# Pooling products of two groups in column halves, and an in-projection block that computes only the columns read for context tiles

## The diff under test

For context tiles the second in-projection block is computed and copied only in the columns 0 to 447 in the first layer (without the swapped rotary copy) and 160 to 447 in the second (without the query latent too). The window means of two groups go to the two halves of the partitions of one PSUM bank, with the matmuls of the two groups alternating; the output products of the first pair of groups move ahead of the Hyena products, those of the second pair stay behind them; each pair waits for both of its `dT` copies. Two PSUM banks fewer are handed out in each layer, so the later jobs get other banks.

```diff
--- before.py
+++ after.py
@@ -440,6 +440,10 @@
 
         def span(streams):
             return slice(256 * streams[0], 512)
+
+        def block_columns(l, b, t):
+
+            return (160 if l else 0, HB - ROPE) if b and t < 2 else (0, HB)
 
 
         @blk.tensor
@@ -620,9 +624,10 @@
                         for t in ts:
                             if l and t < 2:
                                 eng.wait_ge(dve_done, after(f"hT 1 1 {4 * half + 3} 0"))
+                            c0, c1 = block_columns(l, b, t)
                             for k in range(4):
-                                kk, s = 4 * half + k, slice(HB * k, HB * k + HB)
-                                i = split3(os[t][:, 0:HB], hT_hi[:, kk, P * t:P * t + P], hT_lo[:, kk, P * t:P * t + P],
+                                kk, s = 4 * half + k, slice(HB * k + c0, HB * k + c1)
+                                i = split3(os[t][:, c0:c1], hT_hi[:, kk, P * t:P * t + P], hT_lo[:, kk, P * t:P * t + P],
                                            hi[:, s], lo[:, s], kk == 0, kk == 7)
                             if half:
                                 i.then_inc(pe_done, 1)
@@ -635,6 +640,18 @@
                         if l == 0:
                             for n in ((5, 6), (7,), (8, 9), (10,))[2 * b + half]:
                                 filters(0, n)
+
+            def pooled(l, streams, pair):
+
+                sp = span(streams)
+                o = bank(f"yp {l} {pair}")
+                for j in range(2):
+                    eng.wait_ge(act_done, after(f"dT {l} {2 * pair + j}"))
+                for j in range(2):
+                    i = mm(o[GROUP * j:GROUP * j + GROUP, sp], pwts[0:GROUP, 2 * pair + j, :], dT[0:GROUP, j, sp],
+                           start=True, stop=True)
+                i.then_inc(pe_done, 1)
+                did(f"yp {l} {pair}")
 
             def shift_rows():
 
@@ -674,14 +691,18 @@
                 eng.wait_ge(*loaded[f"pool {l}"])
                 for t in tiles_of(streams):
                     eng.wait_ge(act_done, after(f"Bs {l} 0 {t}"))
-                for g in range(4):
-                    o = bank(f"d {l} {g}")
+                for pair in range(2):
+                    o = bank(f"d {l} {pair}")
                     for s in streams:
                         for t in range(2):
-                            i = mm(o[0:GROUP, 256 * s:256 * s + 256], Bm[:, 2 * s + t, GROUP * g:GROUP * g + GROUP],
-                                   pm[:, g, t, :], start=t == 0, stop=t == 1)
+                            for j in range(2):
+                                g = 2 * pair + j
+                                i = mm(o[GROUP * j:GROUP * j + GROUP, 256 * s:256 * s + 256],
+                                       Bm[:, 2 * s + t, GROUP * g:GROUP * g + GROUP], pm[:, g, t, :],
+                                       start=t == 0, stop=t == 1)
                     i.then_inc(pe_done, 1)
-                    did(f"d {l} {g}")
+                    did(f"d {l} {pair}")
+                pooled(l, streams, 0)
                 eng.wait_ge(dve_done, after(f"Y {l}"))
                 for ct in range(2):
                     o = bank(f"y {l} {ct}")
@@ -692,18 +713,6 @@
                             i = mm(o[:, 256 * s:256 * s + 256], Ys[:, ft, a], IS[:, ft, :], start=False, stop=ft == 1)
                     i.then_inc(pe_done, 1)
                     did(f"y {l} {ct}")
-
-            def pooling(l, streams):
-                sp = span(streams)
-                for pair in range(2):
-                    o = bank(f"yp {l} {pair}")
-                    for j in range(2):
-                        g = 2 * pair + j
-                        eng.wait_ge(act_done, after(f"dT {l} {g}"))
-                        i = mm(o[GROUP * j:GROUP * j + GROUP, sp], pwts[0:GROUP, g, :], dT[0:GROUP, g % 2, sp],
-                               start=True, stop=True)
-                        i.then_inc(pe_done, 1)
-                        did(f"yp {l} {pair}", f"yp {l} {pair} {j}")
 
             def values(l, t):
 
@@ -1109,7 +1118,7 @@
                     state["next"] = 0
                 project_in(l, streams)
                 hyena(l, streams)
-                pooling(l, streams)
+                pooled(l, streams, 1)
                 latents(l, streams)
                 attention(l, streams)
                 project_out(l, streams)
@@ -1292,7 +1301,8 @@
                     for t in own_tiles(l, b):
                         eng.wait_ge(pe_done, after(f"B {l} {b} {t}"))
                         o = bank_of(f"B {l} {b} {t}")
-                        nc.scalar.copy(Bm[:, t, HB * b:HB * b + HB], o[:, 0:HB]).then_inc(act_done, 1)
+                        c0, c1 = block_columns(l, b, t)
+                        nc.scalar.copy(Bm[:, t, HB * b + c0:HB * b + c1], o[:, c0:c1]).then_inc(act_done, 1)
                         did(f"Bs {l} {b} {t}", f"read B {l} {b} {t}")
                 if l == 0:
                     filters(0, 10)
@@ -1322,12 +1332,13 @@
             def pooling(l, streams):
                 sp = span(streams)
                 for g in range(4):
-                    eng.wait_ge(pe_done, after(f"d {l} {g}"))
-                    o = bank_of(f"d {l} {g}")
-                    if g >= 2:
-                        eng.wait_ge(pe_done, after(f"yp {l} {(g - 2) // 2} {g % 2}"))
-                    nc.scalar.copy(dT[0:GROUP, g % 2, sp], o[0:GROUP, sp]).then_inc(act_done, 1)
-                    did(f"dT {l} {g}", f"read d {l} {g}")
+                    eng.wait_ge(pe_done, after(f"d {l} {g // 2}"))
+                    o = bank_of(f"d {l} {g // 2}")
+                    if g == 2:
+                        eng.wait_ge(pe_done, after(f"yp {l} 0"))
+                    at = GROUP * (g % 2)
+                    nc.scalar.copy(dT[0:GROUP, g % 2, sp], o[at:at + GROUP, sp]).then_inc(act_done, 1)
+                    did(f"dT {l} {g}", f"read d {l} {g // 2}")
                 for pair in range(2):
                     eng.wait_ge(pe_done, after(f"yp {l} {pair}"))
                     o = bank_of(f"yp {l} {pair}")
```

## The program it belongs to

```python
hl = modulate(rmsnorm(xl, norm1_g[l]), mod_l[0], mod_l[1])
hc = modulate(rmsnorm(xc, norm1_g[l]), mod_c[0], mod_c[1])
# columns: Hyena 768, pooling 256, query latent 384, key/value latent 256, rotary key 32
hy_l, pool_l, cq_l, ckv_l, kpe_l = jnp.split(hl @ w_in[l], IN_SPLITS, axis=-1)
hy_c, pool_c, cq_c, ckv_c, kpe_c = jnp.split(hc @ w_in[l], IN_SPLITS, axis=-1)
k_c, v_c = mla_kv(ckv_c, kpe_c, kv_norm_g[l], w_ukv[l], None)      # no rotation for context
k_l, v_l = mla_kv(ckv_l, kpe_l, kv_norm_g[l], w_ukv[l], rope)
...
def pool_mix(p, pool_w, pool_scale):          # 4 groups of 64 channels, windows 2, 4, 8, 16
    ...
        mean = (cg[:, hi] - cg[:, lo]) / (hi - lo).astype(F32)[None, :, None]
        parts.append(mean - p32[..., sl])
    d = jnp.stack(parts, axis=2)
    y = jnp.einsum('blgc,gcd->blgd', d, pool_w.astype(F32)).reshape(B, L, POOL_WIDTH)
    return (y * pool_scale.astype(F32)).astype(p.dtype)
```

## Where the time went without the edit

| | |
|---|---|
| median of 3 executions | 1589.02 us (1587.99 to 1589.08) |
| the profiled execution, span | 1588.7 us |
| TensorE busy | 1531.8 us, 96% of the span |
| VectorE busy | 658.9 us, 41% |
| ScalarE busy | 374.6 us, 24% |
| DMA, mean over the span | 257 GB/s |
| chain that ended last | TensorE 86%, VectorE 7%, ScalarE 3%, issue 2%, DMA 2% |

### One profiled run, no edit

One profiled execution on the slowest core, in us unless ns is written; L12 is line 12 of the kernel. 1 busy time (PEld: TensorE's weight loads), 2 busy tenths in 40 slices (PEclk: granted clock), 3 DMA queues, 4 the chain that ended last, 5 costly groups with the idle time before them and its releaser, 6 DMA issues.

```text
span 1588.7 us, 29586 instructions
## 1 busy us (share of the span) xinstructions
PE 1531.8 (96%) x12992; PEld 946.5 (60%) x12992; DVE 658.9 (41%) x1446; ACT 374.6 (24%) x665; POOL 37.0 (2%) x66
## 2 busy tenths in 40 slices
PE   5999999999999999999899999999999999999996
PEld 2786567887788887887568353444444443534443
DVE  2945384878887766585464110111100200101023
ACT  3422564432222222243474100000000000000001
POOL 1000000000000000000000000000000000000010
PEclk8999999999999999999999999999999999999998
DMA  9223631434436563333225999999999999999992
GB/s 386 100 102 127 240 133 51 167 137 181 159 133 233 197 232 140 123 103 106 73 67 216 385 369 420 370 420 384 421 386 407 400 403 417 369 420 380 421 418 99
DMA packets 60263, 408.93 MB, mean 257 GB/s; under 512 B 7214, under 2 KB 7246, under 8 KB 19168
## 3 DMA queue, kind: packets, MB, share of 16 engines
q1 hardware_dynamic: 56016, 387.47, 61.9%
q0 software_dynamic: 4112, 19.49, 3.3%
HBM read 403.13 MB, written 3.81 MB: 256 GB/s over the span
## 4 chain that ended last, share of the span: by engine, by line
PE 86%; DVE 7%; ACT 3%; issue 2%; DMA 2%; SPq 0%; DVEq 0%; ACTq 0%
PE PS L1035 29%; PE PS L1058 14%; PE PS L470 10%; PE PS L472 9%; PE PS L471 9%; PE PS L767 2%; DVE w_lo L1670 2%; PE PS L789 2%; DMA arena<-in_ada 2%; DVE XT L2040 1%; PE PS L814 1%; PE PS L480 1%; PE PS L801 1%; PE PS L667 1%; DVE arena L1683 1%
## 5 line engine op out<-in xcount | busy, mean ns | idle before, releaser
L2366 DVE TENSOR_TENSOR arena<-PS,arena 128x256 f32<-128x256 f32 (+1 forms) x72 | 28.3, 393 | 592.3 <-ACT arena L1564 521.6
L470 PE MATMUL PS<-hT_hi,w_hi 128*128 128x512 f32 (+1 forms) x576 | 215.2, 374 | 2.7 <-DVE hT_lo L1818 1.4
L472 PE MATMUL PS<-hT_hi,w_lo 128*128 128x512 f32 (+1 forms) x576 | 212.9, 370 | 0.0
L471 PE MATMUL PS<-hT_lo,w_hi 128*128 128x512 f32 (+1 forms) x576 | 212.8, 369 | 0.0
L1564 ACT ACTIVATE arena<-PS 128x256 f32<-128x256 f32 (+1 forms) x72 | 26.4, 367 | 522.5 <-PE PS L1035 509.3
L1670 DVE TENSOR_TENSOR w_lo<-raw,w_hi 128x2048 fp32r<-128x2048 f32 (+1 forms) x54 | 122.4, 2266 | 21.4 <-ACT w_hi L1166 21.2
L1058 PE MATMUL PS<-wide,XT 128*32 128x256 f32 x2304 | 127.7, 379 | 0.0
L470 PEld LDWEIGHTS PS<-hT_hi,w_hi 128*128 128x128 f32 x576 | 109.0, 189 | 24.7 <-DVE hT_lo L1818 3.2
L472 PEld LDWEIGHTS PS<-hT_hi,w_lo 128*128 128x128 f32 x576 | 109.1, 189 | 18.4
L471 PEld LDWEIGHTS PS<-hT_lo,w_hi 128*128 128x128 f32 x576 | 109.1, 189 | 17.8
L1166 ACT CAST w_hi<-raw 128x2048 fp32r<-128x2048 f32 (+1 forms) x54 | 102.2, 1893 | 58.8 <-PE PS L472 51.0
(11 more groups left out here) (325 smaller groups left out, 1917.3 us busy)
## 6 DMA issues: line engine op xcount, KB each, us to landing
wide<-in_moe_gu SPq DMA_DIRECT2D x51, 1024.0 KB, 10.5
wide<-in_moe_d SPq DMA_DIRECT2D x48, 1024.0 KB, 9.6
arena<-in_moe_gu SPq DMA_DIRECT2D x39, 1024.0 KB, 9.9
raw<-in_moe_gu SPq DMA_DIRECT2D x38, 1024.0 KB, 9.5
raw<-in_ffn SPq DMA_DIRECT2D x33, 1024.0 KB, 4.9
raw<-in_dot SPq DMA_DIRECT2D x28, 1024.0 KB, 4.9
raw<-in_moe_d SPq DMA_DIRECT2D x21, 1024.0 KB, 9.7
wide<-in_moe_last SPq DMA_DIRECT2D x26, 768.0 KB, 6.4
```

The source lines that it names most:

```text
L470: mm(out, s_hi, m_hi, start=start, stop=False)
L471: mm(out, s_hi, m_lo, start=False, stop=False)
L472: return mm(out, s_lo, m_hi, start=False, stop=stop)
L2366: v.tensor_tensor(hh[:, part % 2, 0:w], PS[:, t, 0:w], sg[:, part % 2, 0:w], ALU.mult).then_inc(x_h, 1)
```

## On the chip

Faster: a run takes 0.76% less time than it did.

The changed kernel takes 1577.31 us (median of 5, 1575.14 to 1578.38) against 1589.02 us (median of 5, 1587.57 to 1590.39): ratio 0.9924, 95% interval 0.9912 to 0.9936.

The account below looks back on a forecast made before the run. It took TensorE, waiting on short ScalarE and VectorE chains, to set the order; 3.8 us (first layer) plus 4.9 (second) made 8.7, less a little for unseen waits: 1580.6 us, range 1577.6 to 1584.8.

Parts of the forecast that it names:

- the third query-latent transpose: Behind pooling: its bank is now the first pair's, freed late by VectorE; a new wait, given no size.
- the tail behind the second layer's pooling: Second layer, behind the Hyena products: with one pair of output products and its evictions already done, about 1.8 us less.
- Two groups on column halves side by side: Pooling's window means: should run like attention's value products, 16 in 1.88 us instead of 3.60; first layer 7.12 to 3.8.
- First layer: Three terms: columns 0.6 us, pooling ahead of the Hyena products 1.6, tail behind them 1.6; together 3.8 us less.
- the tail: Stretch behind the Hyena products up to the modulation turn: 1.6 us less in the first layer, about 1.8 in the second.
- Second layer, pooling: Two terms: about 1.0 us saved up to the Hyena products and about 1.8 us behind them.
- first term: Second layer, up to the Hyena products: window means take off 1.7 us, of which about 1 us survives.
- Second layer, columns: Last half of the in-projection block: 24 context-tile matmuls shrink from 480 to 288 columns, 2.1 us less.
- the same cut in the first half of the block: Second layer, granule before the last: its shrinking gains nothing, because that wait ends with the weight split.

Follow-up runs that it names:

- all columns: The changed kernel with all 480 columns computed for context tiles too, so the pooling part of the change alone; 1579.80 us, ratio 0.9950 to the kernel before.

## Afterwards

### Why the prediction had the direction right and the size too small

**The main cause.** The change gained 11.7 us where 8.4 were forecast. Of the 13.6 us that its stages lost in the profiled executions the largest single part, 6.7 us, is neither the pooling (5.5) nor the columns (1.4) but a side effect. With two PSUM banks fewer handed out per layer, the second layer's second value product left bank 0, which the first query product takes. Before, that query product waited 3.64 us until ScalarE had copied the values, the last of its copies there, and then ran at a granted clock of 0.50 over the next 4.9 us, so that the 48 query instructions took 13.64 us. After, there is no wait and they take 10.52 us. With the old bank numbers put back into the changed kernel for the second layer, the wait (3.40 us) and a lower clock return, and the ratio to the kernel before goes from 0.9924 to 0.9964: 0.40% or 6.4 us, give or take some 3, of which about 0.4 us is a longer wait at the query latents. With the value product alone moved to another bank in the kernel before, the time falls from 1587.54 to 1582.30 us (ratio 0.9971, 0.9961 to 0.9982).

So what the forecast described is worth less than it said: with the old bank numbers the changed kernel gains 0.36%, 5.7 us. That 8.4 came within 3.3 us of the measured 11.7 is in part luck, as an effect that it did not have made up for terms that came out smaller: by the stages they give 6.9 us where it summed 8.7.

**The step that failed.** The forecast followed the new bank numbers to one job only, the third query-latent transpose, and named the wait that it gained, without a size of its own. That wait came: 1.46 us in the first layer, 0.67 in the second, for VectorE to read the first pooled pair. It did not follow them to the queries, and so put at nothing the wait that went away there (3.64 us) and the low clock behind it (3.1 us). Moreover it took what the tail behind the second layer's pooling loses, 1.8 us, to be the last thing between pooling and queries, while the chain there ran through ScalarE's key and value copies and ended in that bank.

**Two groups on column halves side by side: right.** The window means were to take as long per product as the attention's value products on two halves: 3.8 us in the first layer and 1.9 in the second, for 7.12 and 3.60. They took 3.67 and 1.88. The page "TensorEngine Tiling (Array Packing)" of the Trainium skill, section "Theoretical Speedup", gives up to twice the speed where a dimension is 64 or less; the trace agrees, with 1.94 and 1.91 for products with 64 output partitions each.

**First layer: right.** 3.8 us were forecast. The columns gave 0.77 us by the stage (0.6 forecast, though 32 of 480 columns less in 48 products of 0.22 us come to 0.7). From the transposes behind the block to the first key product the time fell from 34.82 to 31.68 us, 3.1 us (3.2 forecast): the Hyena products start 1.65 us sooner, held back by VectorE's operand for 0.72 us, and the tail loses the rest.

**Second layer, pooling: first term right, tail too large.** 1.0 us up to the Hyena products and 1.8 us behind them were forecast, 2.8. From the first Fourier product to the first Hyena product it fell from 9.00 to 8.02 us, 1.0 us. To the first latent transpose it fell from 14.65 to 12.25 us, 2.4 us, so the tail lost 1.4; to the first key product, behind the new wait of 0.67 us, 2.1 us are left.

**Second layer, columns: the shorter products right, the clock left out.** 2.1 us were forecast from 24 products of 288 instead of 480 columns, and the stage lost 0.62 us. The forecast said that the same cut in the first half of the block would be lost to the wait for the weight split. It was worse than lost: the pause ahead of the last half grew from 0.63 to 2.67 us, and the clock fell to 0.56 behind it over 3.9 us, a cost that the forecast put at nothing. With the first half left at 480 columns the pause is 0.61 us, the clock stays at 1.00 and the stage takes 9.92 us instead of 12.10, 2.2 us less: the forecast's number. By the total this version (ratio 0.9922) can't be told from the whole change (0.9924), so these figures rest on the traces.

**The sum.** In the stages of the change: 0.8 and 3.1 us in the first layer; 0.6, 2.4, then 3.6 of wait and 3.1 of clock in the second: 13.6 us. With the 2.5 us ahead of the first in-projection product, and 0.7 the other way in the rest of the kernel, that is the 15.4 us between the two profiled executions. The medians give 11.7: the profiled execution of the changed kernel is 2.2 us below its median, and that of the kernel before, by its span, some 1.5 above. Which stages make that up was not followed. The cost of the clock behind the queries' wait is a candidate, not shown, as it was 3.1 us in one execution and 1.65 in that of the run with the old banks.

### What to carry to other kernels

Where buffers are handed out in turn, one job more or fewer moves every later job to another buffer: list, before and after, which reader each later job waits for, up to the next place where numbers are fixed, and look for waits that go as well as for waits that come. Work taken out ahead of a wait that stays is not free where the engine's clock follows its activity: the longer pause can cost time behind it (1.56 us here, by the traces), so put the cut behind the wait. And look for a fixed buffer number that meets the last copy of a queue: here one number was worth about 5 us (4.6 by the ratio, 5.2 by the medians) without any other change.

### What the runs showed of the hardware

A pause of 2.67 us ahead of the last half of the in-projection block was followed by a granted clock of 0.56 over 3.9 us, and one of 2.64 us there, in the changed kernel with the old bank numbers, by 0.63 over 3.9 us, where pauses of 0.6 us at the same place left it at 1.00 (0.63 in the kernel before, 0.61 with all columns and with the cut in the last half only). Pauses of nearly the same length did not cost the same: 3.64 us of waiting ahead of the queries was followed by 3.1 us lost to the clock, 3.40 us at the same place, with the old bank numbers put back into the changed kernel, by 1.65 us. Why these two differ was not followed.
